# The last column groups of thirteen matmul phases take the two-matmul form

## The chip, the core and the metric

The kernel runs on one core of one Trainium2 chip. The metric is the device time of one execution in microseconds, lower is better. Products are made from float32 numbers that are split in two parts, so TensorE (PE in the profile) does several matmuls for each product; ACT is ScalarE, DVE is VectorE, SP the engine that issues the weight loads.

## The reference

Two blocks of a transformer run one after the other on 256 tokens of width 1024: the first has gated linear attention, dilated attention, a squared-ReLU MLP and a gated embedding; the second has two layers of SwiGLU feed-forward pairs around a convolution module and a latent attention. What bears on the change is the form that nearly every step has, a norm, a product with a weight matrix, and a residual:

```python
    h2 = rmsnorm(x, ln2[i])
    x = x + jnp.square(jax.nn.relu(h2 @ w_mlp1[i])) @ w_mlp2[i]
...
for i in range(DEPTH_2):
    h = h + FFN_RES_WEIGHT * swiglu_ffn(rmsnorm_2(h, ffn_norm1[i]), ffn1_w1[i], ffn1_w3[i], ffn1_w2[i])
    m = rmsnorm_2(h, mix_norm[i])
    ...   # convolution module or latent attention on m
    h = h + FFN_RES_WEIGHT * swiglu_ffn(rmsnorm_2(h, ffn_norm2[i]), ffn2_w1[i], ffn2_w3[i], ffn2_w2[i])
```

## The kernel before

The program is a list of phases, one for each weight matrix, in the order in which they run: ha, gla_q, ..., hr, ..., gates, y_gla/y_att, w_out, mlp1, mlp2, w_pg/w_pp, ffn1_up0, ffn1_down0, pw1, pw2, ffn2_up0, ffn2_down0, ffn1_up1, ffn1_down1, mla_a, ..., w_o, ffn2_up1, ffn2_down1. A phase makes its output in groups of 256 columns. A group contracts its rows in blocks of up to four times 128 rows; a block is one load of 512 KB or less into one of 8 slots of `raw` (line 544). For the phases with 1024 contracted rows there are two blocks of four; for mlp2 eight of four; for the down phases, with 2816 rows, six of three and two of two. The text calls one 128-row slice times one 128-column half of the group a place: 16, 64 and 44 places.

Each block passes four engines, in fixed order. SP loads it; the load of block s waits until TensorE has used block s - 8. ACT rounds it to the high part (L970, `ROUND_AHEAD` = 5 blocks ahead of TensorE), DVE subtracts to get the low part (L1235, `REST_AHEAD` = 4 ahead), TensorE uses both. The moving side (`xa`, or `parts` for hidden activations) is kept as high and low part too, next to each other.

A product needs high x high, high x low and low x high. TensorE does this in one of two forms (`product_group`, line 574):
- narrow: three matmuls of 256 columns for each place (L639), all added up in one half of the PSUM bank;
- wide: one matmul of 512 columns (L598), with the weights' high part still and both parts of the activations moving, so that the second half of the bank collects the cross term, and one of 256 (L604) that adds the other cross term to the second half.

The first group of a wide phase goes place by place and waits for each 128-row slice of the moving side (semaphore `ready`); later wide groups do a block's 512-column matmuls and then its 256-column ones, or the reverse, by turns.

Where a group was wide, its two halves must be added when it is evicted: ACT copies the second half to `lohalf` (L998, `take_lohalf`), DVE adds it to the first half into `val` (L1285), and the eviction proper goes on from `val`. Where it was narrow, the eviction reads PSUM directly. Which form a group has is what `halves` (line 150) says. It is asked in TensorE's group, in ACT's and in DVE's `evacuate`, and for the count of `lohalf` copies (line 343).

ACT's program for a group is: the casts for the blocks five ahead, one for each block of the group, then `evacuate`, which is the copy and, for a residual phase, the square of the new x (L1014). DVE's is: the low parts four ahead, then `evacuate`. For a residual phase (`resid`: w_out, mlp2, pw2, w_o and the down phases but the last) that is `add_squares` (L1452), for mlp2 and the down phases a multiplication by the norm (L1394), the new x (L1396 or L1399), its gained halves into xa (two L1250, two L1253, each of which releases one slice to TensorE), and after the last group the closing sums of squares (L1452, L1457), which TensorE turns into the norm's sum (L669) behind the first group of the next phase. The next phase starts at once with xa's slices 0 to 5; slices 6 and 7 are what the last group has made. Two PSUM banks take turns: a group may start when the group two before it is evicted (`val_done`).

Of the kernel before, what the change touches and what calls it, by code (L numbers as in the profile page):

```python
# [60 lines left out]
for _name, _c in GAINS:  # L61
# [18 lines left out]
WIDE = (["gla_q", "gla_k", "gla_v", "hr", "w_out", "mlp1", "mlp2", "pw2", "w_o"] + [f"att_{w}{g}" for w in "qkv" for g in range(3)]  # L80
        + [f"ffn{n}_{w}{i}" for n in (1, 2) for w in ("up", "down") for i in range(2)])
# [49 lines left out]
class Phase:  # L131
# [17 lines left out]

    def halves(self, g):  # L150

        return self.name in WIDE and (g < self.groups - 1 or self.evac[0] in ("keep", "keep_tok"))

    def block(self, g, j):
        return self.block0 + g * len(self.kns) + j
# [1725 lines left out]
```

## Time and profile before

| | |
|---|---|
| median of 3 runs | 1523.23 us (1521.88 to 1523.64) |
| profiled execution | 1522.38 us, its span 1520.7 us |
| TensorE busy | 1489.8 us (98%), 9754 matmuls |
| DVE busy | 1140.4 us (75%) |
| ACT busy | 747.8 us (49%) |
| narrow matmuls of the product groups (L639) | 2880, 285 ns each as modelled |
| weight loads, q1 | 256.41 MB, 56.9% of the 16 DMA engines' span |

The span is the time from the first to the last instruction of the program; the profiled execution's own time has 1.7 us around it. Matmuls overlap in the trace: a row of merged matmuls lasts until the last one's modelled end, some 0.16 us beyond the start of the next, so stretches are best taken from start to start.

### The profile page before, as it was taken

The page shows a single profiled execution, that of the slowest core. Times are in us where ns is not written, and L with a number is a line of the kernel's source. Part 1 is how long each engine was busy: PE and PEld are TensorE (multiplying, and loading weights), DVE is VectorE, ACT ScalarE, POOL GpSimd, SP SyncE. Part 2 cuts the span into 40 slices and gives each one's busy share as a digit, 9 for nine tenths or more (in the row PEclk, how much of TensorE's full clock was granted, in tenths as well). Part 3 has the DMA queues.
Part 4 walks back from the last instruction along what each step waited for, and adds up shares of the span by engine and source line. Part 5 has one row for each costly group of instructions (what it writes and reads, how often), then busy time and mean ns, then how long its engine had stood idle before and what let it go on. Part 6 is the DMA issues. An engine that isn't in the chain of part 4 may idle for free.

```text
span 1520.7 us, 25169 instructions
## 1 busy us (share of the span) xinstructions
PE 1489.8 (98%) x9754; PEld 1329.1 (87%) x9754; DVE 1140.4 (75%) x1517; ACT 747.8 (49%) x1008; POOL 39.5 (3%) x77
## 2 busy tenths in 40 slices
PE   8999999999999999999998999999999999999997
PEld 6878899998888988888986888899888997888887
DVE  6867866789865688787876877678776697887754
ACT  5635456544443375444544545445544444555443
POOL 1000000200000000000121000000000000000000
PEclk9999999999999999999999999999999999999999
DMA  7636665566656466646632666567665654466553
GB/s 233 174 111 180 185 181 155 153 187 185 193 181 193 156 178 192 185 137 186 213 113 71 191 182 192 159 189 211 190 189 156 198 157 146 121 184 191 165 170 111
DMA packets 268919, 260.12 MB, mean 171 GB/s; under 512 B 15702, under 2 KB 267172, under 8 KB 268826
## 3 DMA queue, kind: packets, MB, share of 16 engines
q1 hardware_dynamic: 267120, 256.41, 56.9%
q0 software_dynamic: 1072, 1.98, 0.5%
q8 instruction: 64, 1.05, 0.3%
q10 hardware_dynamic: 634, 0.44, 0.1%
q14 instruction: 29, 0.24, 0.0%
HBM read 257.73 MB, written 1.07 MB: 170 GB/s over the span
## 4 chain that ended last, share of the span: by engine, by line
PE 61%; DVE 2%; ACT 1%; issue 1%; DVEq 0%; ACTq 0%
PE ps L598 30%; PE ps L604 15%; PE ps L639 12%; PE misc L841 2%; PE misc L792 1%; PE misc L673 0%; PE misc L669 0%; DVE wsplit L1235 0%; PE ps L816 0%; PE misc L795 0%; ACT sq L1010 0%; DVE x L1414 0%; DVE plain L1297 0%; DVE acc L1452 0%; DVE work L1412 0%
## 5 line engine op out<-in xcount | busy, mean ns | idle before, releaser
L1235 DVE TENSOR_TENSOR wsplit<-raw,wsplit 128x1024 fp32r<-128x1024 f32 (+2 forms) x532 | 585.3, 1129 | 110.8 <-ACT wsplit L970 99.9
L970 ACT CAST wsplit<-raw 128x1024 fp32r<-128x1024 f32 (+2 forms) x532 | 494.4, 968 | 177.2 <-DMA raw<-in_ffn_w_dram 89.8
L598 PE MATMUL ps<-xa,wsplit 128*128 128x512 f32 x1552 | 398.7, 393 | 0.3 <-PE misc L694 0.3
L598 PEld LDWEIGHTS ps<-xa,wsplit 128*128 128x128 f32 x1552 | 285.2, 188 | 59.6 <-DVE val L1285 1.4
L598 PE MATMUL ps<-parts,wsplit 128*128 128x512 f32 x1068 | 292.0, 397 | 6.8 <-DVE parts L1264 5.5
L598 PEld LDWEIGHTS ps<-parts,wsplit 128*128 128x128 f32 x1068 | 198.3, 190 | 48.2 <-issue 5.9
L998 ACT COPY lohalf<-ps 128x512 f32<-128x512 f32 x152 | 89.0, 585 | 297.3 <-PE ps L598 240.9
L604 PE MATMUL ps<-xa,wsplit 128*128 128x256 f32 x1552 | 232.6, 282 | 0.0
L1285 DVE TENSOR_TENSOR val<-ps,lohalf 128x512 f32<-128x512 f32 x152 | 105.1, 691 | 150.6 <-ACT lohalf L998 150.0
L604 PEld LDWEIGHTS ps<-xa,wsplit 128*128 128x128 f32 x1552 | 211.6, 191 | 6.7
L604 PE MATMUL ps<-parts,wsplit 128*128 128x256 f32 x1068 | 179.9, 283 | 0.0
L639 PE MATMUL ps<-xa,wsplit 128*128 128x256 f32 x1392 | 173.5, 285 | 0.7 <-DVEq L1280 0.7
L639 PEld LDWEIGHTS ps<-xa,wsplit 128*128 128x128 f32 x1392 | 169.8, 192 | 2.7 <-DVEq L1280 0.9
L639 PE MATMUL ps<-parts,wsplit 128*128 128x256 f32 x1308 | 161.2, 284 | 3.1 <-DVEq L1280 3.1
L639 PEld LDWEIGHTS ps<-parts,wsplit 128*128 128x128 f32 x1308 | 159.0, 192 | 4.3 <-DVEq L1280 3.5
L604 PEld LDWEIGHTS ps<-parts,wsplit 128*128 128x128 f32 x1068 | 154.9, 192 | 4.7
L1035 ACT ACTIVATE work<-t 128x512 f32<-128x512 f32 x48 | 30.3, 632 | 97.2 <-DVE t L1324 97.2
L1014 ACT ACTIVATE sq<-x 128x512 f32<-128x512 f32 x36 | 22.5, 631 | 63.5 <-DVE x L1396 40.0
L1264 DVE TENSOR_TENSOR parts<-work,parts 128x512 f32 (+1 forms) x64 | 44.3, 693 | 9.3 <-DVE parts L1263 4.2
L598 PE MATMUL ps<-wsplit,xa 128*128 128x512 f32 x160 | 46.3, 395 | 0.0
L598 PE MATMUL ps<-wsplit,parts 128*128 128x512 f32 x132 | 37.2, 394 | 0.0
L598 PEld LDWEIGHTS ps<-wsplit,xa 128*128 128x128 f32 x160 | 29.4, 188 | 6.3
(263 smaller groups left out, 999.2 us busy)
## 6 DMA issues: line engine op xcount, KB each, us to landing
raw<-in_ffn_w_dram SPq DMA_DIRECT2D x176, 512.0 KB, 3.8
raw<-in_w_in_dram SPq DMA_DIRECT2D x76, 512.0 KB, 3.7
raw<-in_ffn_w_dram SPq DMA_DIRECT2D x96, 384.0 KB, 3.1
raw<-in_w_mlp_dram SPq DMA_DIRECT2D x64, 512.0 KB, 3.6
raw<-in_conv_w_pw_dram SPq DMA_DIRECT2D x24, 512.0 KB, 3.9
raw<-in_ffn_w_dram SPq DMA_DIRECT2D x32, 256.0 KB, 3.1
raw<-in_w_o_gla_dram SPq DMA_DIRECT2D x8, 512.0 KB, 3.6
raw<-in_w_out_dram SPq DMA_DIRECT2D x8, 512.0 KB, 3.5
```

Source lines behind the costliest of these rows:

```text
L598: return mm(ps[:, bank, c, :], still, both.rearrange("p h t -> p (h t)"), start=p.k0[j] + kk == 0, stop=end, skip_group_check=True)
L604: return mm(ps[:, bank, c, T:2 * T], still, moves, start=False, stop=end, skip_group_check=True)
L639: last = mm(ps[:, bank, c, 0:T], still, moves, start=st and n == 0, stop=en and n == 2, skip_group_check=True)
L792: last = mm(o, q[:, t * P:(t + 1) * P], k[:, 0:(t + 1) * P], start=(n == 0), stop=not masked and n == len(terms) - 1, skip_group_check=True)
L841: last = mm(misc[32 * q:32 * q + 32, i, c * T:(c + 1) * T], conv_w(2 * i + c)[:, m, q, :], shifted(i)[:, c, q, 4 * m:4 * m + T], start=(m ...
L970: nc.scalar.copy(wsplit[:, slot, 0:kn, 0, 0:p.width], raw[:, slot, 0:kn, 1, 0:p.width]).then_inc(hi_done, 1)
L998: nc.scalar.copy(lohalf[:, G % 2, :, :], ps[:, G % 2, :, T:2 * T]).then_inc(lohalf_done, 1)
L1014: act_fn(sq[:, q % 2, :, :], src, ACT.Square).then_inc(squared, 1)
L1035: act_fn(gated[:, :, :], t1[:, :, :], ACT.Silu if kind == "swiglu" else ACT.Sigmoid).then_inc(gate_out, 1)
L1235: TT(wsplit[:, slot, 0:kn, 1, 0:p.width], raw[:, slot, 0:kn, 1, 0:p.width], wsplit[:, slot, 0:kn, 0, 0:p.width].bitcast(F32), ALU.subtract ...
L1264: TT(dst[:, :, 1, :], src, dst[:, :, 0, :].bitcast(F32), ALU.subtract).then_inc(ready, n)
L1285: TT(val[:, :, :], total, lohalf[:, G % 2, :, :], ALU.add).then_inc(val_done, 1)
```

## The change

`halves` makes a group wide if its phase is in the list WIDE and the group isn't its last, or if the phase only keeps its result. Now the last group is wide too, but for one kind of eviction, `out`, which only ffn2_down1 has.

```diff
     def halves(self, g):
 
-        return self.name in WIDE and (g < self.groups - 1 or self.evac[0] in ("keep", "keep_tok"))
+        return self.name in WIDE and (g < self.groups - 1 or self.evac[0] != "out")
```

It touches thirteen groups: the last of hr, w_out, mlp1, pw2, w_o, ffn1_up0, ffn2_up0, ffn1_up1 and ffn2_up1 (16 places each), of mlp2 (64) and of ffn1_down0, ffn2_down0 and ffn1_down1 (44 each), 340 places together. The order of the weight loads on SP is the same as before.

On TensorE, at the end of pw2 (its last two groups, then the first matmuls of ffn2_up0 on xa):

```order
 L604 MATMUL ps<-parts,wsplit 128x256 x16
-L598 MATMUL ps<-parts,wsplit 128x512 x8
-L639 MATMUL ps<-parts,wsplit 128x256 x48
+L598 MATMUL ps<-parts,wsplit 128x512 x16
+L604 MATMUL ps<-parts,wsplit 128x256 x16
+L598 MATMUL ps<-parts,wsplit 128x512 x8
 L598 MATMUL ps<-xa,wsplit 128x512
 L604 MATMUL ps<-xa,wsplit 128x256
```

Forty-eight narrow matmuls become 16 of 512 and 16 of 256 columns; the next phase's follow as before.

On ACT, at the end of ffn2_down0 (casts of blocks of two and four slices, then the eviction of the last group, then the casts that belong to ffn1_up1's first group):

```order
 L970 CAST wsplit<-raw 128x2x256 x2
 L970 CAST wsplit<-raw 128x4x256 x5
+L998 COPY lohalf<-ps 128x512
 L1014 ACTIVATE sq<-x 128x512
 L970 CAST wsplit<-raw 128x4x256 x2
```

The copy stands behind the five casts of the next phase's blocks and ahead of the square.

On DVE, at the same place (low parts of the next phase's blocks, then the eviction):

```order
 L1235 TENSOR_TENSOR wsplit<-raw,wsplit 128x4x256 x4
-L1452 TENSOR_TENSOR acc<-acc,sq 128x512
-L1394 TENSOR_TENSOR val<-ps,rstd 128x512
+L1285 TENSOR_TENSOR val<-ps,lohalf 128x512
+L1452 TENSOR_TENSOR acc<-acc,sq 128x512
+L1394 TENSOR_TENSOR val<-val,rstd 128x512
 L1396 SCALAR_TENSOR_TENSOR x<-val,x 128x512
 L1250 TENSOR_SCALAR xa<-x,gain 128x256 x2
```

The addition that waits for the copy comes first, and everything else of the eviction is behind it.

## Rows read from the trace of the kernel before

**Rows 1.** The page, part 1: busy us, share of the span, instructions of each engine.
```profile
PE 1489.8 (98%) x9754; PEld 1329.1 (87%) x9754; DVE 1140.4 (75%) x1517; ACT 747.8 (49%) x1008; POOL 39.5 (3%) x77
```

**Rows 2.** Timeline, TensorE, mlp2's end: start us, us, engine, line, operation, names, count.
```profile
486.23 3.82 PE L598 MATMUL ps<-parts,wsplit 128*128 128x512 f32 x16
489.88 2.08 PE L604 MATMUL ps<-parts,wsplit 128*128 128x256 f32 x16
491.80 2.00 PE L598 MATMUL ps<-parts,wsplit 128*128 128x512 f32 x8
493.64 23.20 PE L639 MATMUL ps<-parts,wsplit 128*128 128x256 f32 x192
516.67 5.92 PE L639 MATMUL ps<-xa,wsplit 128*128 128x256 f32 x48
```

**Rows 3.** Timeline, TensorE, in ffn2_down0; then last groups of ffn1_down0 and ffn1_down1.
```profile
1005.21 2.91 PE L598 MATMUL ps<-parts,wsplit 128*128 128x512 f32 x12
...
1009.39 2.91 PE L598 MATMUL ps<-parts,wsplit 128*128 128x512 f32 x12
...
1017.75 15.99 PE L639 MATMUL ps<-parts,wsplit 128*128 128x256 f32 x132
...
725.52 15.99 PE L639 MATMUL ps<-parts,wsplit 128*128 128x256 f32 x132
...
1203.00 15.99 PE L639 MATMUL ps<-parts,wsplit 128*128 128x256 f32 x132
```

**Rows 4.** Timeline, ACT, ends of mlp2, ffn1_down0, ffn2_down0, ffn1_down1; idle before in brackets.
```profile
519.05 0.63 ACT L1014 ACTIVATE sq<-x 128x512 f32<-128x512 f32 x1 [7.43 <-DVE x L1396]
...
741.15 1.05 ACT L970 CAST wsplit<-raw 128x1024 fp32r<-128x1024 f32 x1 [1.24 <-DMA raw<-in_conv_w_pw_dram]
...
1034.43 1.06 ACT L970 CAST wsplit<-raw 128x1024 fp32r<-128x1024 f32 x1 [2.05 <-DMA raw<-in_ffn_w_dram]
...
1219.24 1.06 ACT L970 CAST wsplit<-raw 128x1024 fp32r<-128x1024 f32 x1 [1.55 <-DMA raw<-in_mla_w_a_dram]
```

**Rows 5.** DMA issues from 1026 to 1035 us: count, size, median us to landing.
```profile
raw<-in_ffn_w_dram SPq DMA_DIRECT2D x5, 512.0 KB, 5.5
```

**Rows 6.** Timeline, DVE, ffn2_down0: eviction of the group before last, then the last.
```profile
1018.57 0.69 DVE L1285 TENSOR_TENSOR val<-ps,lohalf 128x512 f32<-128x512 f32 x1 [2.57 <-ACT lohalf L998]
...
1021.41 0.62 DVE L1250 TENSOR_SCALAR xa<-x,gain 128x256 fp32r<-128x256 f32 x2
...
1033.78 0.69 DVE L1452 TENSOR_TENSOR acc<-acc,sq 128x512 f32<-128x512 f32 x1
...
1035.96 0.62 DVE L1250 TENSOR_SCALAR xa<-x,gain 128x256 fp32r<-128x256 f32 x2
1036.61 0.88 DVE L1253 SCALAR_TENSOR_TENSOR xa<-x,gain,xa 128x256 fp32r<-128x256 f32 x2
...
1038.13 0.42 DVE L1457 TENSOR_TENSOR acc<-acc 128x256 f32<-128x256 f32 x1
```

**Rows 7.** Timeline, TensorE: start of slice 6 in ffn1_up1's first group, in mlp1's.
```profile
1037.82 0.40 PE L598 MATMUL ps<-xa,wsplit 128*128 128x512 f32 x1
...
340.46 0.40 PE L598 MATMUL ps<-xa,wsplit 128*128 128x512 f32 x1
```

**Rows 8.** Timeline, DVE, end of w_out.
```profile
337.12 0.69 DVE L1452 TENSOR_TENSOR acc<-acc,sq 128x512 f32<-128x512 f32 x1
...
339.22 0.88 DVE L1253 SCALAR_TENSOR_TENSOR xa<-x,gain,xa 128x256 fp32r<-128x256 f32 x2
```

**Rows 9.** Timeline, TensorE, around two idle times; last row a window's busy times and PEclk.
```profile
532.54 1.70 PE L639 MATMUL ps<-parts,wsplit 128*128 128x256 f32 x12 [2.34 <-DVEq L1280]
...
660.27 0.70 PE L669 MATMUL misc<-acc,ones 128*128 128x256 f32 x2 [2.32 <-DVE acc L1457]
660.62 3.74 PE L598 MATMUL ps<-parts,wsplit 128*128 128x512 f32 x8
...
661.50:663.50 2.00, 2.00 (x6) 1.52 (x6) 1.95 (x2) 1.74 (x2) 0.00 (x0) 0.50 0.00 0
```

## The prediction

> **What bounds the kernel now.** I read the page's busy times first, then TensorE's timeline, then at each phase end the timelines of ACT and DVE. TensorE is busy for 98% of the span [rows 1], and where one phase's last group hands over to the next phase's first it does not pause: mlp2's last group starts at 493.64 and the next phase's first matmul at 516.67, 23.03 us for 192 matmuls in an unbroken stream [rows 2]. So a gain must shorten TensorE's stream, and a loss must come from making it wait. A product group consists of "places" (a block of 128 contracted rows times a half of the 256 columns). In the narrow form a place is three matmuls of 256 columns; in the wide form it is one of 512 and one of 256.
>
> **What the wide form gives.** In steady state 16 wide places take 3.65 us of 512-column matmuls (486.23 to 489.88) and 1.92 us of 256-column ones (to 491.80), 5.57 together; a quarter of the narrow 64-place group is 23.03 / 4 = 5.76. That is 0.19 us for 16 places and 4 x 0.19 = 0.75 for mlp2 [rows 2]. In the down phases 12 wide places take 4.18 us (1005.21 to 1009.39), so 44 take 15.33; the narrow last group's row says 15.99, of which 0.16 is the last matmul's overlap (23.20 against 23.03 at mlp2), so 15.83: 0.5 us [rows 2, 3]. Thirteen groups change: nine of 16 places (hr, w_out, mlp1, pw2, w_o and four up phases), mlp2 with 64, and three down phases with 44. Gross gain: 9 x 0.19 + 0.75 + 3 x 0.5 = 3.9 us. The weight loads fall from three to two for each place, and the columns streamed stay at 768.
>
> The Trainium skill, page "TensorE: Matmul & The Clock Gate", section "Back-to-back issue gap", gives an isolated gap of N / 2.4 + 2.5 ns. By it a narrow place would be 3 x 109 = 327 ns and a wide one 216 + 109 = 325, so an estimate from that page of the gross gain over 340 places is under 1 us. The rows say 360 and 348 ns, and the page itself warns that weight loads are missing from the formula; the sum goes by the rows.
>
> **What the wide form costs at a phase end.** The eviction gets a copy on ACT (L998) and an addition on DVE (L1285), which must be over before DVE can begin x. Where nobody is waiting for that, it is free. That holds for hr, mlp1 and the four up phases: their last group's result is read a group later or more (the up phases' is contracted at the end of the down phase's first group, some 15 us on [rows 3]), and both engines have idle time between evictions. If that cover were gone, each would cost at most the 1.3 us by which an eviction grows (below). So 6 x 0.19 = 1.1 us is kept.
>
> The other seven ends (w_out, mlp2, pw2, w_o, three down phases) feed the norm: x, then its gained halves in xa, which the very next group contracts at once. It takes xa's blocks in order, and the last group's are k = 6 and 7, so there is cover of 12 places. How much of it is used today shows at the end of ffn2_down0. The group ends at 1033.74; narrow, DVE reaches the first xa operation at 1035.96, 2.22 us on, and the first of its two L1253 (which releases k = 6) is over at about 1037.09, half way through the 0.88 us [rows 6]. TensorE starts k = 6 at 1037.82 [rows 7], and loads its weights some 0.1 earlier. Spare: about 0.6 us. One phase group earlier, in the wide form, DVE starts L1285 at 1018.57, 0.66 after the group's end at 1017.75 + 0.16 = 1017.91 [rows 3] (of which some 0.62 is the copy), and the first xa operation at 1021.41: 3.50 us after the end, 1.28 more than narrow. So k = 6 is released 4.59 us after the *start of the copy* (3.46 + 1.13), and with 0.1 for restarting TensorE begins it 4.69 after. Today it begins it 4.08 us after the group's old end, or 4.16 where the next phase starts narrow (36 of 48 matmuls at 5.76 us for all, less the overlap of 0.16) [rows 2, 7]. Net delay of the next phase against today, with d the start of the copy after the group's old end: d + 0.61 or d + 0.53. The square sum behind it (L1457, 6.05 us after the copy) arrives just as the four remaining places are through, and adds nothing.
>
> **Where d comes from: ACT's order.** On ACT the copy stands behind the cast (L970) for the block five ahead. After narrow groups this did not matter. At mlp2's end ACT sat idle for 7.43 us [rows 4], so the copy starts 0.04 after the new end, d = -0.75 + 0.04 = -0.71: net -0.2. In the down phases the blocks five ahead are the next phase's, 512 KB each, and they are wanted every 2.1 us (6 places); they take 5.5 us to land here, and the cast waits for them [rows 5]. That last cast starts at 741.15, 1034.43 and 1219.24 and takes 1.05 us, and the copy can follow it [rows 4]. The old ends are 725.52 + 15.99 = 741.51, 1017.75 + 15.99 = 1033.74 and 1203.00 + 15.99 = 1218.99 [rows 3]. So d = 0.69, 1.74 and 1.30, and the net delays are 0.69 + 0.53 = 1.2 (pw1 follows, narrow), 1.74 + 0.61 = 2.35 (ffn1_up1, wide) and 1.30 + 0.53 = 1.85 (mla_a, narrow). Sum 5.4 us. What these loads do in the changed kernel the trace does not show. They are issued up to 0.33 us earlier (30 places x 11 ns), but they already land more slowly than they are issued, so I take 0.1 each, 0.3 in all; the bounds are 0 and 1.0.
>
> In w_out, pw2 and w_o both copy and addition have cover, since DVE only comes to the eviction at 337.12 at w_out's end, 0.7 after the group, its weight halves being first; only the addition is left, 0.66 us (2.84 from L1285 to the first xa operation against 2.18 from L1452) [rows 6, 8]. k = 6 is released at about 339.71 and begun at 340.46 [rows 7, 8]; with TensorE 0.19 earlier the spare of 0.65 turns into a stall of 0.2 and 0.1 of restart, a net +0.1. Three times: 0.3 (bounds: 3 x -0.19 if nothing waits, 3 x 0.66 if all is exposed).
>
> **The clock.** TensorE would idle for the net delay plus what it saved: 2.8 us after ffn2_down0, 2.3 after ffn1_down1, 1.7 after ffn1_down0, 0.6 after mlp2. In this trace an idle time of 2.32 us at 660.27 was followed by a granted clock of 0.50, the 1.2 GHz level: the eight 512-column matmuls behind it ran 3.74 us against 2.00 at 2.4 GHz, a loss of 1.7 us. Another idle time, 2.34 us at 532.54, was not followed by a fall that lengthened anything [rows 2, 9]. So of two like it one fell. I give the idle of 2.8 a chance of 0.6, that of 2.3 one of 0.45, that of 1.7 one of 0.1; one fall is the likeliest count, +1.7.
>
> The same page of the Trainium skill ("Why this matters for your kernels") asks only that idle gaps stay under about 3 us. By it none of these would drop the clock, and the result would be the rival without a fall; the row at 660.27 speaks against it.
>
> **Sum.** -1.1 (six ends) - 0.2 (mlp2) + 0.3 (three ends) + 5.4 - 0.3 (three down phases) = +4.1; with one fall of the clock +5.8. The profiled execution took 1522.38 us around a span of 1520.7, 0.85 under the median of 1523.23. It would become 1528.2, and the median 1523.23 + 5.8 = 1529.0.
>
> **Rivals.** (a) *No fall of the clock*: 1523.2 + 4.1 = 1527.3. For it: the idle at 532.54. (b) *Two or more falls*: 1530.7. (c) *The copy is not held up*: were the late blocks landed 1.7 us sooner, each down phase would cost like mlp2, d = -0.5 + 0.04 = -0.46: +0.07 to +0.15. Sum -1.1 - 0.2 + 0.3 + 0.3 = -0.7, 1522.5. Against it: three of three such casts begin after or just before the end. (d) *Faster*: at all seven ends the first group's 12 places hide the longer eviction, because TensorE does not reach k = 6 before it is there. Then the 3.9 us are all kept: 1519.3. It decides at a spare of 1.28 us; the rows show 0.6 to 0.7. (e) *The last groups are no cheaper wide* (the order of their blocks makes TensorE wait for weight halves): 1529.0 + 3.9 - 1 = 1532, with 1 for the stalls that shrink when TensorE comes later. The groups before them, in the same order, show no such wait [rows 3].
>
> **How the numbers follow.** Forecast 0.38, (a) 0.22, (b) 0.22, (c) 0.11, (d) 0.04, (e) 0.03. The range 1526.0 to 1531.5 takes in the forecast, (a), (b) and the bounds of the loads, and leaves out (c), (d) and (e). 0.2% (3.0 us) is about what a measurement of this kernel can tell from no change; the bound lies at 1526.3. Slower by more: 0.38 + 0.20 + 0.22 + 0.03 = 0.83; within: 0.12; faster by more: 0.05.
>
> **What would show it.** Right: the line of narrow matmuls (L639) loses 3 x 340 = 1020 of them; in TensorE's waits, new idle times before L598 or L639 that end with DVE's xa (L1253), 2 to 3 us after ffn2_down0 and some 0.6 after mlp2; L998 starting right behind L970 at three ends; the six other ends 0.19 us shorter; a stretch at a granted clock of 0.5 behind one of the idle times. Wrong: if at the down phases' ends the cast ended before the group, if TensorE's idle there were under 1 us, or if the narrow groups' 0.19 did not come back.

## The result, and the profile after

| | before | after |
|---|---|---|
| median, 20 runs each | 1522.89 us (1521.37 to 1524.10) | 1525.35 us (1521.52 to 1526.83) |
| ratio, 95% interval | | 1.0015 [1.0008, 1.0021], +1.2 to +3.2 us |
| profiled execution, its span | 1522.38, 1520.7 us | 1524.76, 1523.0 us |

The kernel became slower by 2.5 us by the medians (0.15% by the ratio), under the 0.2% that the prediction set as its bound; 1529.0 and a range from 1526.0 were too high.

The page after, part 1, to be held against [rows 1]:

```profile
PE 1489.0 (98%) x9414; PEld 1312.8 (86%) x9414; DVE 1148.1 (75%) x1529; ACT 755.9 (50%) x1021; POOL 39.6 (3%) x77
```

Four groups of instructions after, all of them with busy us and mean ns, then the idle time before them and what ended it: TensorE's 512-column and narrow matmuls on xa, DVE's addition, ACT's copy.

```profile
L598 PE MATMUL ps<-xa,wsplit 128*128 128x512 f32 x1632 | 418.1, 393 | 1.5 <-DVE xa L1253 1.2 <-PE misc L694 0.3
...
L639 PE MATMUL ps<-xa,wsplit 128*128 128x256 f32 x1152 | 144.7, 285 | 2.4 <-DVE xa L1253 1.8 <-DVEq L1280 0.7
...
L1285 DVE TENSOR_TENSOR val<-ps,lohalf 128x512 f32<-128x512 f32 x165 | 114.1, 691 | 163.3 <-ACT lohalf L998 162.0 <-DVE x L1463 0.8
...
L998 ACT COPY lohalf<-ps 128x512 f32<-128x512 f32 x165 | 96.8, 586 | 300.6 <-PE ps L598 249.8 <-PE ps L604 50.8
```

340 instructions went from TensorE (9754 to 9414), and the idle time that ends with xa (L1253) is new: 1.2 + 1.8 = 3.0 us. An idle time in brackets counts from the modelled end of the matmul before; from start to start TensorE loses 0.26 to 0.31 us more at each of these places.

Timeline of TensorE after, end of mlp2, then the four places where it now waits at xa's slice 6, in the first groups of w_pg0, pw1, ffn1_up1 and mla_a, and a fifth, at the norm's sum behind mla_a (answers [rows 2, 7]):

```profile
491.10 3.82 PE L598 MATMUL ps<-parts,wsplit 128*128 128x512 f32 x16
...
513.36 2.00 PE L598 MATMUL ps<-parts,wsplit 128*128 128x512 f32 x8
515.20 4.47 PE L639 MATMUL ps<-xa,wsplit 128*128 128x256 f32 x36
520.00 1.70 PE L639 MATMUL ps<-xa,wsplit 128*128 128x256 f32 x12 [0.32 <-DVE xa L1253]
...
744.64 1.69 PE L639 MATMUL ps<-xa,wsplit 128*128 128x256 f32 x12 [0.45 <-DVE xa L1253]
...
1037.65 0.50 PE L598 MATMUL ps<-xa,wsplit 128*128 128x512 f32 x1 [1.20 <-DVE xa L1253]
...
1223.60 1.70 PE L639 MATMUL ps<-xa,wsplit 128*128 128x256 f32 x12 [0.98 <-DVE xa L1253]
...
1240.96 0.70 PE L669 MATMUL misc<-acc,ones 128*128 128x256 f32 x2 [0.40 <-DVE acc L1443]
```

mlp2's last group starts at 492.94 and the next phase at 515.20: 22.26 us against 23.03 [rows 2]. ACT after, at the ends of ffn1_down0, ffn2_down0 and ffn1_down1 (answers [rows 4]): the copy L998 still follows the late cast, but the cast is earlier.

```profile
739.10 1.05 ACT L970 CAST wsplit<-raw 128x1024 fp32r<-128x1024 f32 x1 [0.28 <-DMA raw<-in_conv_w_pw_dram]
740.06 0.58 ACT L998 COPY lohalf<-ps 128x512 f32<-128x512 f32 x1
...
1032.11 1.05 ACT L970 CAST wsplit<-raw 128x1024 fp32r<-128x1024 f32 x1 [0.75 <-DMA raw<-in_ffn_w_dram]
1033.07 0.58 ACT L998 COPY lohalf<-ps 128x512 f32<-128x512 f32 x1
...
1218.06 1.05 ACT L970 CAST wsplit<-raw 128x1024 fp32r<-128x1024 f32 x1 [0.81 <-DMA raw<-in_mla_w_a_dram]
1219.01 0.58 ACT L998 COPY lohalf<-ps 128x512 f32<-128x512 f32 x1
```

The chain of waits of ffn2_down0's end after says the same in order of time, the load first:

```profile
1027.55 4.54 DMA raw<-in_ffn_w_dram
...
1033.07 0.59 ACT lohalf L998
1033.66 0.02 issue
1033.68 0.70 DVE val L1285
1034.38 0.02 issue
1034.40 0.69 DVE acc L1452
1035.10 0.61 DVE val L1394
1035.71 0.02 issue
1035.73 0.70 DVE x L1396
1036.44 0.03 issue
1036.46 0.63 DVE xa L1250 x2
1037.09 0.03 issue
1037.11 0.49 DVE xa L1253
1037.61 0.04 issue
1037.65 0.50 PE ps L598
```

### The profile page after: what moved, and what is told of

Its sections match the earlier page's. It is cut to its first block, busy times and chain, and to the rows that moved or that the text cites. A ratio compares the mean times of both kernels' runs of the same rounds, so it can differ in the third digit from the quotient of the medians.

```text
span 1523.0 us, 24519 instructions
## 1 busy us (share of the span) xinstructions
PE 1489.0 (98%) x9414; PEld 1312.8 (86%) x9414; DVE 1148.1 (75%) x1529; ACT 755.9 (50%) x1021; POOL 39.6 (3%) x77
## 3 DMA queue, kind: packets, MB, share of 16 engines
q8 instruction: 62, 1.02, 0.3%
## 4 chain that ended last, share of the span: by engine, by line
PE 58%; DVE 4%; issue 1%; ACT 1%; DMA 1%; DVEq 0%; ACTq 0%; SPq 0%
PE ps L598 32%; PE ps L604 17%; PE ps L639 5%; PE misc L841 2%; PE misc L792 1%; DVE wsplit L1235 0%; PE misc L673 0%; DVE acc L1452 0%; DMA raw<-in_mla_w_a_dram 0%; DMA raw<-in_ffn_w_dram 0%; DMA raw<-in_conv_w_pw_dram 0%; PE misc L669 0%; DVE rstd L1269 0%; PE ps L816 0%; DVE val L1285 0%
## 5 line engine op out<-in xcount | busy, mean ns | idle before, releaser
L1235 DVE TENSOR_TENSOR wsplit<-raw,wsplit 128x1024 fp32r<-128x1024 f32 (+2 forms) x532 | 585.0, 1130 | 106.7 <-ACT wsplit L970 95.8
L970 ACT CAST wsplit<-raw 128x1024 fp32r<-128x1024 f32 (+2 forms) x532 | 495.2, 970 | 167.9 <-DMA raw<-in_ffn_w_dram 82.1
L598 PE MATMUL ps<-xa,wsplit 128*128 128x512 f32 x1632 | 418.1, 393 | 1.5 <-DVE xa L1253 1.2
L598 PE MATMUL ps<-parts,wsplit 128*128 128x512 f32 x1328 | 354.9, 396 | 6.8 <-DVE parts L1264 5.5
L598 PEld LDWEIGHTS ps<-xa,wsplit 128*128 128x128 f32 x1632 | 299.8, 188 | 64.8 <-DVE xa L1253 2.3
L598 PEld LDWEIGHTS ps<-parts,wsplit 128*128 128x128 f32 x1328 | 246.1, 190 | 57.5 <-issue 5.9
L998 ACT COPY lohalf<-ps 128x512 f32<-128x512 f32 x165 | 96.8, 586 | 300.6 <-PE ps L598 249.8
L604 PE MATMUL ps<-xa,wsplit 128*128 128x256 f32 x1632 | 243.0, 282 | 0.0
L1285 DVE TENSOR_TENSOR val<-ps,lohalf 128x512 f32<-128x512 f32 x165 | 114.1, 691 | 163.3 <-ACT lohalf L998 162.0
L604 PE MATMUL ps<-parts,wsplit 128*128 128x256 f32 x1328 | 214.2, 283 | 0.0
L604 PEld LDWEIGHTS ps<-parts,wsplit 128*128 128x128 f32 x1328 | 188.9, 192 | 6.4
L639 PE MATMUL ps<-xa,wsplit 128*128 128x256 f32 x1152 | 144.7, 285 | 2.4 <-DVE xa L1253 1.8
L639 PE MATMUL ps<-parts,wsplit 128*128 128x256 f32 x528 | 66.4, 285 | 3.1 <-DVEq L1280 3.1
L639 PEld LDWEIGHTS ps<-parts,wsplit 128*128 128x128 f32 x528 | 64.3, 192 | 3.6 <-DVEq L1280 3.5
L598 PE MATMUL ps<-wsplit,xa 128*128 128x512 f32 x160 | 46.4, 395 | 0.0
L598 PE MATMUL ps<-wsplit,parts 128*128 128x512 f32 x132 | 37.2, 394 | 0.0
L598 PEld LDWEIGHTS ps<-wsplit,xa 128*128 128x128 f32 x160 | 29.4, 188 | 6.3
```

The costliest lines, as they stand in the source:

```text
L598: return mm(ps[:, bank, c, :], still, both.rearrange("p h t -> p (h t)"), start=p.k0[j] + kk == 0, stop=end, skip_group_check=True)
L604: return mm(ps[:, bank, c, T:2 * T], still, moves, start=False, stop=end, skip_group_check=True)
L639: last = mm(ps[:, bank, c, 0:T], still, moves, start=st and n == 0, stop=en and n == 2, skip_group_check=True)
L970: nc.scalar.copy(wsplit[:, slot, 0:kn, 0, 0:p.width], raw[:, slot, 0:kn, 1, 0:p.width]).then_inc(hi_done, 1)
L998: nc.scalar.copy(lohalf[:, G % 2, :, :], ps[:, G % 2, :, T:2 * T]).then_inc(lohalf_done, 1)
L1235: TT(wsplit[:, slot, 0:kn, 1, 0:p.width], raw[:, slot, 0:kn, 1, 0:p.width], wsplit[:, slot, 0:kn, 0, 0:p.width].bitcast(F32), ALU.subtract ...
```

## The ledger

Whole executions scatter by 2 us and more, much of it at their start: the second product group, gla_q's first, starts 17.1 to 17.5 us into the span in eight of the traces and 18.9 to 20.3 in the six others (after_timed, copy_first, no_add, narrow_long, sum_early, sum_early_rest). So I compared traces step by step, from the start of one group to the start of another, and a timed difference is to be read with its interval. The table has the difference to the trace before, in us; three traces of the changed kernel stand side by side (the second and third are runs described below).

| stretch | predicted | after | after_again | after_timed |
|---|---|---|---|---|
| six unawaited ends | -1.1 | -1.1 | -1.1 | -1.1 |
| mlp2's end and w_pg0 | -0.2 | -0.17 | -0.17 | -0.18 |
| w_out, pw2, w_o and next group | +0.3 | +0.2 | +0.2 | +0.2 |
| ffn1_down0 and pw1 | +1.1 | +0.22 | +0.86 | +0.10 |
| ffn2_down0 and ffn1_up1 | +2.25 | +1.02 | +0.98 | +1.23 |
| ffn1_down1 and mla_a | +1.75 | +0.76 | +1.02 | +0.71 |
| mla_kr (norm's sum) | 0 | +0.63 | +0.62 | +0.61 |
| w_o and the stretch ahead of it | 0 | +1.2 | 0.0 | +1.3 |
| clock fall behind a new idle time | +1.7 | 0 | 0 | 0 |

Without the last two rows the three traces sum to +1.5, +2.4 and +1.5 us. The row of w_o holds a fall of the clock that has no new idle time ahead of it; more on it below. Falls at 532 and 660 us, which the trace before has too, stand in no row.

## Experiments

A timed difference in us is that of the medians, unless the text says otherwise; in brackets behind a ratio stands its 95% interval. An edit that adds lines shifts the line numbers behind it: TensorE's L598 is L602 in narrow_long, DVE's L1235, L1285 and L1452 are L1237, L1289 and L1456 in sum_early.

**free_six and fed_seven: the change in two halves.** One has only the six ends that nobody waits for, the other only the seven that feed a norm.

```diff
-        return self.name in WIDE and (g < self.groups - 1 or self.evac[0] in ("keep", "keep_tok"))
+        return self.name in WIDE and (g < self.groups - 1 or self.evac[0] in ("keep", "keep_tok", "func", "relu2", "swiglu"))
```

```diff
-        return self.name in WIDE and (g < self.groups - 1 or self.evac[0] in ("keep", "keep_tok"))
+        return self.name in WIDE and (g < self.groups - 1 or self.evac[0] in ("keep", "keep_tok", "resid"))
```

> Only the six last groups whose result nobody waits for become wide (hr, mlp1, four up phases); the seven that feed a norm stay narrow. Theory (TensorE's stream is 0.18 us shorter for each, and both engines have cover for the longer eviction): -1.1 us against before, no new idle time on TensorE. Rival (the longer eviction costs something even there, because DVE or ACT fall behind): 0 or slower.

> Only the seven last groups that feed a norm become wide. Theory: the whole loss is here, the changed kernel's +2.5 us plus the 1.1 us that the other six give, so +3.6 us against before, with idle times of TensorE at its start of slice 6 as in the changed kernel. Rival (the loss comes from elsewhere, as from the fall of the clock before w_o): +1 to +2.5 us.

free_six: 1521.68 against 1522.72 us, 0.9992 [0.9983, 1.0001]. fed_seven: 1526.65, 1.0026 [1.0017, 1.0035]. So -1.0 and +3.9 us; the first can't be told from no change by its times alone. In free_six's trace each of the six steps is 0.18 or 0.19 us shorter and every next group unchanged. The loss is all in the seven. fed_seven's trace has the longest new idle time of all, and a fall of the clock stands right behind it; TensorE at that place, then, in a fence of its own, a window (its bounds, length, busy times of PE, PEld, DVE, ACT, POOL, the granted clock, DMA share, GB/s):

```profile
1039.37 0.51 PE L598 MATMUL ps<-xa,wsplit 128*128 128x512 f32 x1 [1.74 <-DVE xa L1253]
1039.71 0.39 PE L604 MATMUL ps<-xa,wsplit 128*128 128x256 f32 x1
1039.89 0.63 PE L598 MATMUL ps<-xa,wsplit 128*128 128x512 f32 x1
```

```profile
1039.80:1043.00 3.20, 3.20 (x11) 2.73 (x10) 3.17 (x4) 2.26 (x3) 0.00 (x0) 0.50 0.09 28
```

**copy_first: the copy ahead of the late cast.** The changed kernel, with ACT's copy moved one place forward at the three down ends.

```diff
                             for j in range(len(p.kns)):
+                                if p.name in ("ffn1_down0", "ffn2_down0", "ffn1_down1") and g == 3 and j == 7:
+                                    take_lohalf(p, g, None, 0)
                                 ahead(p, g, j, None)
```

> The changed kernel, but at the three down phases' ends ACT does the copy (L998) before the cast for the last block five ahead. Theory (ACT's order behind a late load sets when the copy starts): the copies start 0.04 us after the group's end in place of 0.17, 0.85 and 0.69; idle on TensorE at slice 6 falls to 0.3 to 0.5 us at all three; -1.6 us against the changed kernel, +0.9 against before. Rival (DVE's own chain sets it, or the delayed cast is then late for its low part): as the changed kernel, +2.5.

1523.63 against 1522.72 us, 0.9997 [0.9988, 1.0006]. The medians differ by +0.9 us, the ratio says -0.5 [-1.8, +0.9]; the expected +0.9 is the interval's upper end. The steps of the trace sum to -0.1. All three copies start 0.04 us after their group, and the next groups lose 0.59, 0.70 and 0.59 us in place of 0.71, 1.51 and 1.25. ACT at ffn2_down0's end:

```profile
1034.20 0.59 ACT L998 COPY lohalf<-ps 128x512 f32<-128x512 f32 x1 [0.76 <-PE ps L598]
1034.69 1.05 ACT L970 CAST wsplit<-raw 128x1024 fp32r<-128x1024 f32 x1
```

So the order on ACT costs 1.6 us of the three delays in the first trace after, and the 0.6 us each that are left belong to what stands behind the copy; sum_early below tests that.

**no_add and narrow_long: TensorE's form and the eviction's, each alone.** `halves` is asked by TensorE as well as by the eviction; here the eviction (and the count of its copies) asks `long_evac`.

```diff
-            nlow += sum(p.halves(g) for g in range(p.groups))
+            nlow += sum(p.long_evac(g) for g in range(p.groups))
...
-                if p.halves(g):
+                if p.long_evac(g):
```

In no_add `halves` is that of the changed kernel and `long_evac` has the condition of before; in narrow_long it is the other way round. So no_add leaves the cross terms, which its wide groups collect in the second half of the bank, out of the sums, and narrow_long adds to the sums what an earlier group left there.

> TensorE as in the changed kernel, all thirteen groups wide, but their eviction as in the kernel before: it reads the first half of the PSUM bank alone, so the cross terms of these groups are left out of the sum. Theory: the gross gain alone, 9 x 0.18 + 0.76 + 3 x 0.49 = 3.9 us, so -3.9 against before, less up to 0.3 where DVE is late at w_out, pw2 and w_o. Rival (an earlier end of the group is not used, as the evictions and loads set the pace): -2 or less.

> TensorE as in the kernel before, the thirteen last groups narrow, but evicted the long way: ACT copies the second half of the PSUM bank and DVE adds it, so what an earlier group left there gets into their sums. Theory (the loss is the longer eviction alone, and it adds to the gain of 3.9 to 4.8 us that TensorE's wide groups gave by themselves): idle at slice 6 of about 0.1 at w_out, pw2 and w_o, 0.6 at mlp2, 1.3, 2.0 and 1.6 at the three down phases and 0.6 in the latent attention's norms, 6.3 us together, so +6.3 against before, and +1.7 where a fall of the clock follows one of the idle times. Rival (the longer eviction costs only where TensorE arrives earlier): +3 or less.

no_add: 1517.91 us, 0.9968 [0.9956, 0.9980], -4.8 us with -3.9 in its interval. Its trace has no idle time at slice 6, and its steps sum to -3.6. narrow_long: 1525.98 against 1522.15, 1.0024 [1.0014, 1.0033]: +3.8 us, where I expected +6.3. The sign is as the theory has it, the size is not: its copies start 0.04, 1.17 and 0.98 us after the groups' ends, where [rows 4] gave 0.69, 1.74 and 1.30. The steps of its trace sum to +5.3, which is above the timed interval of +2.1 to +5.0; its profiled execution, 1531.09 us, is the longest of its ten, and no run explains the difference. The rival of +3 or less (the long eviction costs only where TensorE arrives earlier) isn't excluded by the time, but it is by the trace: behind mlp2 and ffn1_down0, whose narrow groups ended no earlier than before, the next groups lost 0.60 us each. TensorE in it, at slice 6 behind ffn2_down0:

```profile
1043.41 0.50 PE L602 MATMUL ps<-xa,wsplit 128*128 128x512 f32 x1 [1.52 <-DVE xa L1257]
```

**before_again and after_again: how far one trace can be trusted.**

> The kernel before, once more with a trace, for the scatter of the loads: the last cast of the three down phases (L970) starts after the start of the last group by 15.6, 16.7 and 16.2 us in the first trace. Theory (wide groups let these loads be issued and land earlier): again over 15.6 on average. Rival (it was one slow execution): 15.2 as in the changed kernel. The falls of the clock are looked at too.

> The changed kernel, once more with a trace. Theory: the last casts start 14.7 to 15.4 us after the start of the last group, as in its first trace, so 0.7 to 1.0 us earlier than in the kernel before. Rival: up to 16 in one of them. The wait at mla_kr's norm (0.6 us) stands again; a fall of the clock before w_o (1.2 us in the first trace) may or may not.

1522.88 and 1524.06 us. Gross gain and mlp2 repeat to 0.02 us. In before_again the three casts start 15.69 us after their groups' starts on average (14.27, 16.98 and 15.81), where I expected over 15.6: it holds by the mean, but one of the three is earlier than all three of after_again. What doesn't repeat is the start of the late cast, and with it that of the copy: in after_again the next group of ffn1_down0 loses 1.35 us and not 0.71. The table gives, for every trace in which the cast isn't placed behind the copy, its start after that of the down phase's last group:

| end | narrow last group | wide last group | means |
|---|---|---|---|
| ffn1_down0 | 15.63, 14.27, 15.82, 15.41, 14.17 | 14.70, 15.34, 14.20, 14.19, 15.11 | 15.06, 14.71 |
| ffn2_down0 | 16.68, 16.98, 15.98, 16.87, 16.20 | 15.39, 15.36, 15.60, 15.93, 15.64 | 16.54, 15.58 |
| ffn1_down1 | 16.24, 15.81, 15.86, 15.76, 16.01 | 15.23, 15.50, 15.19, 15.45, 15.46 | 15.94, 15.37 |

Narrow are before, before_again, free_six, six_mlp2 and narrow_long; wide are after, after_again, after_timed, fed_seven and no_add. The first of each list is the trace shown. (mla_narrow, below, has a narrow ffn1_down1 too, with 15.55.) With wide groups the cast starts 0.35, 0.96 and 0.57 us earlier by the means, and the trace before lay 0.57, 0.14 and 0.30 later than its kind's mean. At ffn1_down0 the two lists overlap almost wholly, at the other two ends they don't overlap.

The same ten traces say where the earlier start comes from. The cast starts 0.02 or 0.03 us after its load has landed; the next table has the issue of that load, after the start of the group, and its time to landing (mean, and lowest to highest):

| end | issued, narrow | issued, wide | to landing, narrow | to landing, wide |
|---|---|---|---|---|
| ffn1_down0 | 10.98 | 10.63 | 4.06 (3.17 to 4.82) | 4.05 (3.53 to 4.68) |
| ffn2_down0 | 11.17 | 10.82 | 5.35 (4.79 to 5.79) | 4.74 (4.51 to 5.09) |
| ffn1_down1 | 10.98 | 10.63 | 4.94 (4.75 to 5.25) | 4.71 (4.54 to 4.85) |

The issue is 0.35 us earlier with wide groups, in every trace, and at all three ends that advance reaches the cast in full; at the last two the load also lands faster, by 0.61 and 0.23 us.

**mla_narrow: the one end with a second victim.** copy_first, with ffn1_down1's last group narrow again.

```diff
-        return self.name in WIDE and (g < self.groups - 1 or self.evac[0] != "out")
+        return self.name in WIDE and (g < self.groups - 1 or (self.evac[0] != "out" and self.name != "ffn1_down1"))
```

> As copy_first, but the last group of ffn1_down1, ahead of the latent attention, is narrow again. Theory (DVE has no idle time in the phases mla_a and mla_kr, so the 1.28 us that the long eviction adds on DVE comes out again as a wait of 0.6 us at mla_kr's norm, beside the 0.6 at slice 6): -0.7 us against copy_first, about even with or 0.2 above before. Rival (only TensorE's wait at slice 6 counts): -0.1 against copy_first.

1521.60 against 1522.15 us, 0.9993 [0.9984, 1.0002]. In the trace both mla_a's and mla_kr's delay are gone (0.00 and 0.00 against 0.59 and 0.61 in copy_first). So the wide end cost there 0.59 + 0.61 - 0.49 = +0.7 net in the traces; the times of the two kernels can't tell them apart. The delay at mla_kr is one that I had not foreseen. In mla_a DVE has almost no idle time, only pauses of 0.16 us within an eviction. DVE before, then after:

```profile
1223.72 2.36 DVE L1235 TENSOR_TENSOR wsplit<-raw,wsplit 128x1024 fp32r<-128x1024 f32 x2
1225.99 1.75 DVE L1269 RECIPROCAL rstd<-root 128x256 f32<-128x256 f32 x1
...
1239.28 0.41 DVE L1443 TENSOR_TENSOR acc<-sq 128x256 f32<-128x256 f32 x1
```

```profile
1224.92 2.35 DVE L1235 TENSOR_TENSOR wsplit<-raw,wsplit 128x1024 fp32r<-128x1024 f32 x2
1227.19 1.75 DVE L1269 RECIPROCAL rstd<-root 128x256 f32<-128x256 f32 x1
...
1240.48 0.42 DVE L1443 TENSOR_TENSOR acc<-sq 128x256 f32<-128x256 f32 x1
```

TensorE starts mla_a at 1218.82 before and at 1218.16 after. Against these starts DVE is 1.86 us later after the change at the first row, and still 1.86 us later 16 us on, at L1443, on whose result TensorE's L669 waits. That is what TensorE loses in the two steps, 1.25 + 0.63 us. before_again shows that the spare there is small: with a narrow end it lost 0.54 us at the same place.

**sum_early: take the closing sum out of the path.** All thirteen ends wide, copy first, and at the last eviction the square sum of the group before (L1452) is done while the copy runs, not between the addition and the multiplication, where the chain above shows it with 0.69 us.

```diff
                 if p.halves(g):
+                    if kind == "resid" and g == 3:
+                        add_squares(pair_of[p.name], g)
                     v.wait_ge(lohalf_done, lin(p.low0 + g + 1, per, i))
...
-                if kind == "resid" and g >= 2:
+                if kind == "resid" and g == 2:
```

> All thirteen groups wide, the copy ahead of the last cast at the three down phases (as copy_first), and DVE adds up the squares of the group before last (L1452) while it waits for the last group's end, not between the eviction's addition and x; the sums are the same. Theory (the chain from the group's end to slice 6 is what is left, 4.6 us against the 4.1 that 12 places hide): it becomes 4.0, no idle at slice 6 after mlp2 and the down phases, each end keeps its 0.76 or 0.49; w_out, pw2 and w_o stay at +0.06, since DVE is busy there anyway, and 0.3 is lost at mla_kr: -2.9 us against before. Rival (the next sum behind it, L1457, then holds TensorE at the norm's matmul): as copy_first, 0.

1521.02 against 1523.23 us, 0.9986 [0.9977, 0.9995]: -2.2 us by the medians, with the expected -2.9 in the interval of -3.5 to -0.8. The steps of its trace, clock falls left out, sum to -1.2 only. Behind mlp2, ffn1_down0 and ffn1_down1 the next group's delay is -0.01 us: nothing waits. DVE at ffn1_down0's end:

```profile
738.23 1.23 DVE L1237 TENSOR_TENSOR wsplit<-raw,wsplit 128x1024 fp32r<-128x1024 f32 x1 [0.71 <-ACT wsplit L970]
739.37 0.68 DVE L1456 TENSOR_TENSOR acc<-acc,sq 128x512 f32<-128x512 f32 x1
740.30 0.69 DVE L1289 TENSOR_TENSOR val<-ps,lohalf 128x512 f32<-128x512 f32 x1 [0.24 <-ACT lohalf L998]
```

Behind ffn2_down0 TensorE still lost 1.39 us, though the copy started 0.09 after the group. The late one there was DVE itself, with low parts of blocks whose casts had come late:

```profile
1030.12 2.49 DVE L1237 TENSOR_TENSOR wsplit<-raw,wsplit 128x1024 fp32r<-128x1024 f32 x2 [3.77 <-ACT wsplit L970]
1032.53 0.68 DVE L1456 TENSOR_TENSOR acc<-acc,sq 128x512 f32<-128x512 f32 x1
1033.13 0.68 DVE L1289 TENSOR_TENSOR val<-ps,lohalf 128x512 f32<-128x512 f32 x1
```

The copy was over at 1031.84, and the addition began at 1033.13; 0.60 of the 1.29 us between them is the moved sum (L1456) itself, which here stood in the way. So the late loads reach the eviction by two queues, ACT's and DVE's; moving the copy closes only the first. And the delay at mla_kr stayed (+0.62), although mla_a's was gone. That fits a DVE that is late by one operation more in a stretch without idle time, but no run took that operation away there alone.

**sum_early_rest: at the three short ends, the last low part behind the eviction.**

```diff
+                            if p.name in ("w_out", "pw2", "w_o") and g == 3 and j == 1:
+                                continue
...
+                        if p.name in ("w_out", "pw2", "w_o") and g == 3:
+                            ahead(p, g, 1, None)
```

> As sum_early, and at w_out, pw2 and w_o DVE makes the last low part (L1235) behind the eviction, not ahead of it. Theory (there DVE's queue, not ACT's copy, delays x): 0.2 us more at each, -3.5 us against before. Rival (the low part is then late, or the norm's root waits behind it): no better than sum_early or worse.

The last two lines stand behind DVE's `evacuate`. 1520.77 us, 0.9983 [0.9974, 0.9992]: -2.5 us, faster than the kernels before and after; the steps of its trace, clock falls left out, sum to -2.85. The expected -3.5 lies in the interval of -4.0 to -1.2. In it ffn1_up1 lost 0.48 us where sum_early lost 1.39, at the copy's +0.04: how late the loads are varies from one execution to the next. The +0.24 us of mlp1, ffn2_up0 and ffn2_up1 in sum_early are -0.01 here; against sum_early's time the difference of 0.25 us is below what these runs can tell.

**six_mlp2: only the ends with cover.** free_six and mlp2's.

```diff
-        return self.name in WIDE and (g < self.groups - 1 or self.evac[0] in ("keep", "keep_tok"))
+        return self.name in WIDE and (g < self.groups - 1 or self.evac[0] in ("keep", "keep_tok", "func", "relu2", "swiglu") or self.name == "mlp2")
```

> The six last groups whose result nobody waits for, and mlp2's, wide; nothing else changed. Theory (the sum of the ends as the traces gave them): 6 x -0.19 - 0.17 = -1.3 us against before. Rival: mlp2's end costs more than its 0.76: -1 or less.

1520.88 against 1523.23 us, 0.9986 [0.9977, 0.9995]: -2.35, with -1.3 in the interval of -3.5 to -0.8; its steps in the trace sum to -1.3. It needs one line, and the times can't tell it from the two kernels before it.

**after_timed: the changed kernel beside these.**

> The changed kernel beside the three others on the same chip: +2.0 to +2.5 us against before, from -3.9 for TensorE's stream and 0.25 at each of w_out, pw2 and w_o, 0.6 at mlp2, 0.1 to 1.4 at ffn1_down0, 1.5 at ffn2_down0 and ffn1_down1, 0.6 at mla_kr. A trace in which an idle time at slice 6 is over 1.8 us shows a fall of the clock behind it, as in fed_seven; one under 1.5 doesn't.

1524.86 us, 1.0012 [1.0002, 1.0021], +1.6 us; the expected +2.0 to +2.5 lie within +0.3 to +3.2. Its longest idle time at slice 6 is 1.42 us, and no fall of the clock follows it. No trace has one over 1.8, so that half of the expectation stayed untested.

## Why the prediction was too high

*Gross gain, 3.9 us: right.* Every end of 16 places is 0.19 us shorter, mlp2's 0.77, the down ends 0.49 each: 9 x 0.19 + 0.77 + 1.47 = 3.95. The estimate from the Trainium skill's formula (page "TensorE: Matmul & The Clock Gate", section "Back-to-back issue gap") was under 1 us; the rows decided rightly. In no_add's trace 3.6 of it were kept.

*The six ends and mlp2: right*, -1.1 and -0.17; free_six shows the first alone.

*w_out, pw2, w_o: right.* +0.24 - 0.19 = +0.05 each for the +0.1 predicted.

*The formula of the net delay: right.* It gives d + 0.61 or d + 0.53, with d the copy's start after the group's old end. In the trace after, the copy starts 0.17, 0.85 and 0.69 us after the new ends, which are 0.5 earlier: d = -0.33, 0.35, 0.19. The formula gives 0.20, 0.96 and 0.72 us; measured are 0.22, 1.02 and 0.76.

*The start of the copy: wrong, and this is the step that failed.* (The term for a fall of the clock, below, failed with it.) The prediction took d = 0.69, 1.74 and 1.30 from [rows 4], the casts of one trace, and allowed the loads to become earlier by 0.1 each. They became earlier by 0.35, 0.96 and 0.57 (means of five traces against five), 1.9 us in all for 0.3; and the one trace lay late by 0.57 + 0.14 + 0.30 = 1.0 us. The two together are 2.6 us more than was allowed, and the three down ends came out at 2.0, 2.9 and 2.0 us in three traces, in place of 5.1. The bound of 1.0 us for the loads was too narrow. It rested on the thought that loads which "already land more slowly than they are issued" gain little from an earlier issue. They gained all of it: the issue moved by 0.35 us, as the prediction had it with 0.33, and the casts moved by that much at all three ends. The rest, 0.61 and 0.23 us at two ends, is a faster landing. The row of issues after, from the same stretch as [rows 5], reads

```profile
raw<-in_ffn_w_dram SPq DMA_DIRECT2D x4, 512.0 KB, 4.8
```

and the load that the last cast waited for took 4.54 us, where that of the trace before took 5.48. Why they landed faster wasn't tested; no experiment changed the loads alone.

*"L1457 arrives just as the places are through, and adds nothing": right at all seven.* But the same lateness of DVE came to TensorE one norm later, at L669 behind L1443, +0.62 us. The prediction followed each delay only to the first group behind it. mla_narrow shows that this end causes it, though before_again lost 0.54 us there with a narrow one.

*The clock: wrong.* One fall behind a new idle time was called likeliest, because I expected idle times of 2.8, 2.3 and 1.7 us. They were 1.20, 0.98 and 0.45, and nothing fell behind them; nor behind 1.42 in after_timed or 1.52 in narrow_long. (The prediction reckoned from start to start, which gives 0.3 us more than the bracket of a row; so its 2.8 was to be held against [rows 9] as 2.5, and what came are 1.51, 1.25 and 0.71 in its own terms.) It fell behind 1.74 us in fed_seven, where ffn1_up1's first group lost 3.18 us for 1.5 in after. The Trainium skill, page "TensorE: Matmul & The Clock Gate", section "Why this matters for your kernels", asks only that idle gaps between matmuls stay under about 3 us; the trace of fed_seven, like that of before at 660 us [rows 9], disagrees.

*The signs.* The 1020 narrow matmuls, the new idle times that end with xa, L998 right behind L970 and the 0.19 us at the six ends all came. One sign of being wrong came too: TensorE's idle time under 1 us at a down phase's end (0.45 and 0.98), and behind mlp2 it was 0.32, not some 0.6.

*Rivals.* (a), no fall, came closest with 1527.3. Of (c), the copy not held up, copy_first is the direct test: -0.7 predicted, -0.1 by its trace, and the difference is the 0.6 us at mla_kr.

Sum of what the runs show: -1.1 - 0.2 + 0.2 + 2.0 to 2.9 + 0.6 = +1.5 to +2.4 us, and falls of the clock that come and go. The timed +1.2 to +3.2 holds it. Against the +5.8 forecast that is 2.2 to 3.1 us less at the down ends and 1.7 less for a fall of the clock, and 0.6 more at mla_kr.

## What stays open

In the traces of after, after_timed, no_add, narrow_long and sum_early, the clock fell to its 1.2 GHz level for a stretch between 1297 and 1310 us, in the latent attention ahead of w_o, near an idle time of TensorE of 1.41 us; in the nine others, with the same idle time (1.41 or 1.42), it did not. The window of after:

```profile
1301.70:1305.00 3.30, 3.30 (x16) 3.20 (x16) 1.79 (x5) 2.53 (x4) 0.00 (x0) 0.50 0.02 5
```

It costs 0.6 to 1.3 us in the five traces. Neither trace of the kernel before had it; but after_again, which is the changed kernel, hadn't either. Whether the change makes it more frequent wasn't settled. The fall at 660 us [rows 9] likewise stood behind the idle time at 532 in some traces, at both places in sum_early_rest's and at neither in sum_early's.

## What to carry to other kernels

- Cheaper work on the bounding engine is worth only what the hand-over behind it has spare: count, for every end, the operations from the last product to the first one that needs its result, and set them against the products that can run before. Here the spare was 0.6 us and the eviction grew by 1.3; six ends with slack and the long mlp2 paid, three short ends came out about even (+0.05 us each), three behind late loads did not pay. An operation that is queued into such a path without need (L1452) is what to move first: that gave back all of the wait at slice 6 where no load was late, though not the one at the second norm (mla_kr).
- A term that rests on when a DMA lands needs several traces. One trace was up to 0.6 us off the mean of its kind here, and with a faster consumer the load was issued 0.35 us earlier and the cast behind it started 0.35 to 0.96 us earlier.
- Follow a delay of an engine until a row shows it idle, not to the first reader only.

## What the runs showed of the hardware

The granted clock fell to 0.50 right behind an idle time of 1.74 us at 1039 us, and not behind idle times of 0.98 to 1.52 us at the ends of the down phases. At other places all fourteen traces have the same idle times of TensorE, but not the same falls: around the 1.41 us ahead of w_o the clock fell in five, around the 2.34 us at 532 in four, around the 2.2 to 2.3 us at 660 in ten, and around the 5.53 us at about 823 in all fourteen. So the length of an idle time doesn't by itself tell here whether the clock falls. The same 512 KB load landed after 3.17 to 4.82 us in five traces of kernels with the same last group (ffn1_down0, narrow), and the cast that hung on it started up to 1.65 us apart in them.
